# Transposing transfers for the pool columns and the memory, and a folding in blocks of 128 rows

## The diff under test

The transposes of the pool columns and of the memory leave TensorE. SyncE issues a transposing transfer for each 128 rows of w_in (128 x 384) as these have landed, and two for the normalized memory (128 x 1024 each). The pool columns then lie in three blocks of 128 rows that do not end where the groups of 96 end; pool_w is laid into a zeroed matrix with six transfers, and each bank of the folding is filled by three matmuls, of 3 x 128, 3 x 64 and 3 x 64 columns, in place of four of 96. The memory is scaled by its weight on VectorE, after the transposition. The second gate block of chunk 0 goes ahead of the folding, and ScalarE's work on the memory ahead of its copies of the pool blocks.

```diff
@@ -38,8 +38,8 @@
 
     order = [("params",), ("T", 0), ("first",), ("t", 1, 2), ("t", 1, 3)]
     order += blocks("gp", 3, 1) + blocks("q", 2, 1)
-    order += blocks("ga", 2, 1) + [("foldT",), ("in", "gc0", 0), ("fold",), ("in", "gc1", 0)] + blocks("xp", 3, 0)
-    order += [("in", "gc2", 0), ("in", "gc0", 1), ("in", "gc1", 1), ("mT",), ("in", "xp0", 1), ("in", "gc2", 1)]
+    order += blocks("ga", 2, 1) + [("in", "gc0", 0), ("in", "gc1", 0), ("fold",)] + blocks("xp", 3, 0)
+    order += [("in", "gc2", 0), ("in", "gc0", 1), ("in", "gc1", 1), ("in", "xp0", 1), ("in", "gc2", 1)]
     order += [("k",), ("v",), ("in", "xp1", 1), ("in", "xp2", 1)]
     order += [("s", 0, 0), ("in", "xc0", 0), ("in", "xc1", 0), ("s", 0, 1), ("in", "xc2", 0)]
     order += [("in", "cg0", 0), ("attn", 0), ("in", "cg1", 0), ("in", "cg2", 0)]
...
@@ -218,9 +214,10 @@
         ps = st.enter_context(nc.psum_tensor("ps_all", [128, 8, 512], F32))
 
 
-        poolw_f = xr[2][0:96, 0:384].rearrange("p (g d) -> p g d", g=4)
-        scale_f = xr[3][0:96, 0:384].rearrange("p (g d) -> p g d", g=4)
-        WT = YT[1][0:96].rearrange("p a b -> p (a b)")
+        poolw_f = xr[2][:, 0:576].rearrange("p (a n) -> p a n", a=3)
+        scale_f = xr[3][:, 0:384]
+        pws = tpost[:, 0:384].bitcast(BF16)
+        WT = YT[1][:].rearrange("p a b -> p (a b)")[:, 0:3072].rearrange("p (a r) -> p a r", a=3)
         hbm = [xr[2][:, 512 * i:512 * (i + 1)].bitcast(BF16) for i in range(2)]
         memT = xr[3][:].bitcast(BF16).rearrange("p (a m) -> p a m", a=KB)
         prew_col = pcol[:, 0:8]
...
@@ -352,46 +353,24 @@
                         e.wait_ge(s_xts, KB * (c - 2) + kb + 1)
                     if name == "xp0" and c == 0:
                         read_out(("fold", kb))
+                    if name == "gc0" and c == 0:
+                        e.wait_ge(s_win[1][kb], 16)
                     if name == "xc0" and c == 0:
                         e.wait_ge(s_win[2][kb], 16)
                     ins = e.matmul(ps[:, b, :], lhsT=weights(name, kb), rhs=xT[c % 2][:, kb, :],
                                    start=(kb == 0), stop=(kb == KB - 1))
                 ins.then_inc(s_fill[b])
 
-            def fold_transposes():
-                for g in range(4):
-                    b = take(("foldT", g))
-                    for kb in range(KB):
-                        if g == 0:
-                            e.wait_ge(s_win[1][kb], 16)
-                        o = COL["xp"] + 96 * g
-                        ins = e.transpose(out=ps[0:96, b, :].bitcast(BF16)[:, kb * 128:(kb + 1) * 128],
-                                          in_=w_in_sb[:, kb, o:o + 96], identity=ident_b[:])
-                    ins.then_inc(s_fill[b])
-
             def fold():
-                e.wait_ge(s_pws, 1)
-                for g in range(4):
-                    read_out(("foldT", g))
+                e.wait_ge(s_pws, 3)
                 for kb in range(KB):
                     b = take(("fold", kb))
-                    for g in range(4):
-                        o = ps[:, b, 0:384].rearrange("p (q g r) -> p q g r", q=3, g=4)[:, :, g, :]
-                        ins = e.matmul(o, lhsT=WT[:, g * 1024 + kb * 128:g * 1024 + (kb + 1) * 128],
-                                       rhs=pws[:, g, :].rearrange("c (r q) -> c q r", q=3), start=True, stop=True)
-                    ins.then_inc(s_fill[b])
-
-            def mem_transposes():
-                for i in range(2):
-                    e.wait_ge(s_hbm, i + 1)
-                for h in range(2):
-                    b = take(("mT", h))
-                    for kk in range(4):
-                        for i in range(2):
-                            o = kk * 256 + i * 128
-                            a = (4 * h + kk) * 128
-                            ins = e.transpose(out=ps[:, b, :].bitcast(BF16)[:, o:o + 128], in_=hbm[i][:, a:a + 128],
-                                              identity=ident_b[:])
+                    e.wait_ge(s_wt[kb], 16)
+                    o = ps[:, b, 0:384].rearrange("p (q g r) -> p q (g r)", q=3, g=4)
+                    for a, (m, n, at) in enumerate([(0, 128, 0), (32, 64, 384), (64, 64, 576)]):
+                        ins = e.matmul(o[:, :, m:m + n], lhsT=WT[:, a, kb * 128:(kb + 1) * 128],
+                                       rhs=pws[:, at:at + 3 * n].rearrange("c (m q) -> c q m", q=3),
+                                       start=(a == 0), stop=(a == 2))
                     ins.then_inc(s_fill[b])
 
             def keys():
...
@@ -399,8 +378,8 @@
                 for p in range(2):
                     b = take(("k", p))
                     for kb in range(KB):
-                        if p == 0 and kb % 4 == 0:
-                            read_out(("mT", kb // 4))
+                        if p == 0:
+                            e.wait_ge(s_mts, kb + 1)
                         ins = e.matmul(ps[:, b, 0:NM], lhsT=E[:, kb, p * 128:(p + 1) * 128], rhs=memT[:, kb, :],
                                        start=(kb == 0), stop=(kb == KB - 1))
                     ins.then_inc(s_fill[b])
...
@@ -651,29 +626,22 @@
                     query(c, p)
                 gate("ga0", c)
                 gate("ga1", c)
-            for g in range(1, 4, 2):
-                b = filled(("foldT", g))
-                e.activation(out=WT[:, g * 1024:(g + 1) * 1024], in_=ps[0:96, b, :].bitcast(BF16), func=AF.Copy).then_inc(s_read[b])
             gate("gc0", 0)
+            gate("gc1", 0)
             for kb in range(1, KB, 2):
                 b = filled(("fold", kb))
                 e.activation(out=w_in_sb[:, kb, COL["xp"]:COL["xp"] + 384], in_=ps[:, b, 0:384], func=AF.Copy).then_inc(s_read[b])
-            gate("gc1", 0)
+            for j in range(2):
+                e.wait_ge(s_mem[j], 16)
+                sumsq(xr[j][:], junk[:], ss_m[:, j:j + 1])
+            exp_table()
+            rstd(ln_m, ss_m, rstd_m, 0, 2, s_rsm)
             for j in range(3):
                 pool_in(0, j)
-                if j < 2:
-                    e.wait_ge(s_mem[j], 16)
-                    sumsq(xr[j][:], junk[:], ss_m[:, j:j + 1])
-            exp_table()
-            rstd(ln_m, ss_m, rstd_m, 0, 2, s_rsm)
             silu_table()
             gate("gc2", 0)
             gate("gc0", 1)
             gate("gc1", 1)
-            for kb in range(KB):
-                b = filled(("mT", kb // 4))
-                e.activation(out=memT[:, kb, :], in_=ps[:, b, :].bitcast(BF16)[:, (kb % 4) * 256:(kb % 4 + 1) * 256],
-                             func=AF.Copy, scale=memw_col(kb)).then_inc(s_read[b])
             pool_in(1, 0)
             gate("gc2", 1)
             for p in range(2):
...
@@ -818,14 +786,23 @@
                     e.tensor_scalar(out=xT[c % 2][:, kb, :], in0=xT[c % 2][:, kb, :], scalar1=prew_col[:, kb:kb + 1],
                                     scalar2=None, op0=ALU.mult).then_inc(s_xts)
 
+            def pool_weights_zero():
+                e.memset(xr[2][:, 0:576], 0.0).then_inc(s_pwz)
+                linked(e.memset(pws[:, 192:384], 0.0))
+
             def pool_weights():
-                e.wait_ge(s_poolw, 32)
-                e.tensor_tensor(out=pws[:], in0=poolw_f, in1=scale_f, op=ALU.mult).then_inc(s_pws)
-
-            def fold_rows():
-                for g in range(0, 4, 2):
-                    b = filled(("foldT", g))
-                    e.tensor_copy(out=WT[:, g * 1024:(g + 1) * 1024], in_=ps[0:96, b, :].bitcast(BF16)).then_inc(s_read[b])
+                e.wait_ge(s_poolw, 112)
+                after()
+                for a, at in enumerate((0, 384, 576)):
+                    e.tensor_tensor(out=pws[:, at:at + 192], in0=poolw_f[:, a, :], in1=scale_f[:, 96 * a:96 * a + 192],
+                                    op=ALU.mult).then_inc(s_pws)
+
+            def mem_weights():
+                for i in range(2):
+                    e.wait_ge(s_mt[i], 16)
+                for kb in range(KB):
+                    e.tensor_scalar(out=memT[:, kb, :], in0=memT[:, kb, :], scalar1=memw_col(kb), scalar2=None,
+                                    op0=ALU.mult).then_inc(s_mts)
 
             def fold_out():
                 for kb in range(0, KB, 2):
...
@@ -956,13 +933,14 @@
                 transposed(0, pr)
             for i in range(4):
                 input_scale(1, i)
+            pool_weights_zero()
             for pr in range(4):
                 transposed(1, pr)
             pool_weights()
-            fold_rows()
             fold_out()
+            mem_scale()
             pool_chain(0, 0)
-            mem_scale()
+            mem_weights()
             pool_chain(0, 1)
             pool_chain(0, 2)
             pool_chain(1, 0)
...
@@ -1077,7 +1055,8 @@
                     elif i < 2:
                         e.wait_ge(s_hbm, i + 1)
                     elif i == 2:
-                        filled(("mT", 1))
+                        e.wait_ge(s_mt[0], 16)
```

(37 more changed lines are left out.)

## What the kernel has to compute

```python
def hybrid_layer(x, mem, pre_w, mem_norm_w, w_in, conv_w, pool_w, pool_scale, w_kv, w_out, post_w):
    h = rmsnorm(x, pre_w)
    proj = h @ w_in                                   # 1024 -> 2816
    xc, bg, cg, gc, xp, gp, q, ga = split(proj)       # 384 384 384 384 384 384 256 256
    y_conv = bg * short_conv_causal(cg * xc, conv_w)
    y_pool = multiscale_pool(xp, pool_w, pool_scale)  # 4 groups of 96 channels, windows 2, 4, 8, 16
    y_att = memory_attention(q, rmsnorm(mem, mem_norm_w), w_kv)   # 256 memory rows, 4 heads
    y = concat([y_conv * silu(gc), y_pool * silu(gp), y_att * silu(ga)]) @ w_out
    return x + rmsnorm(y, post_w)

def multiscale_pool(u, pool_w, pool_scale):
    # for each group g: diff = (mean of the last win rows of u) - u
    mixed = einsum('bsgc,gcd->bsgd', diff, pool_w)    # a 96 x 96 matrix for each group
    return mixed.reshape(b, s, 384) * pool_scale
```

## Baseline

| | us |
|---|---|
| median of three runs (477.74 to 478.18) | 477.75 |
| the profiled execution: its own time / its span | 478.86 / 477.3 |
| TensorE (PE) busy, share of the span | 456.7, 96% |
| VectorE (DVE) busy | 332.7, 70% |
| ScalarE (ACT) busy | 259.3, 54% |
| mean busy share of the 16 DMA engines, 50 to 60 us / 60 to 70 us / from 80 us | 1.09 / 1.07 / 0.44 |
| granted TensorE clock, 30 to 40 us / from 40 us on | 0.85 / 1.00 |

### One profiled run, no edit

The page is one execution under the profiler, slowest core; times in us unless marked ns, Lnnn a source line. Parts: engine busy times, 40 slices in busy tenths (PEclk is TensorE's granted clock), DMA queues, the critical chain, the costliest instruction groups (busy, mean ns, idle before and its releaser), DMA issues.

```text
span 477.3 us, 8214 instructions; the slowest of 8 cores (473.4 to 477.3 us)
## 1 busy us (share of the span) xinstructions
PE 456.7 (96%) x2383; PEld 208.8 (44%) x2383; DVE 332.7 (70%) x501; ACT 259.3 (54%) x513; POOL 33.6 (7%) x84
## 2 busy tenths in 40 slices
PE   2779999999999999999999999999999999999995
PEld 2434645444444444444444444444444444444442
DVE  3522288898898288864998568973998558852887
ACT  4445596674744565456653756446744734436343
POOL 3910001010000000000001000000001000000000
PEclk9889999999999999999999999999999999999999
DMA  6999999738218831991239511791138121521124
GB/s 188 225 166 208 175 154 240 255 38 210 111 44 145 285 147 44 173 301 57 89 86 229 197 63 44 153 314 65 44 101 200 56 88 45 145 77 45 45 83 183
DMA packets 44989, 65.86 MB, mean 138 GB/s; under 512 B 27801, under 2 KB 30994, under 8 KB 44946
## 3 DMA queue, kind: packets, MB, share of 16 engines
q1 hardware_dynamic: 39680, 56.40, 40.0%
q0 software_dynamic: 5216, 8.91, 12.6%
q10 hardware_dynamic: 50, 0.01, 0.0%
HBM read 51.16 MB, written 16.78 MB: 142 GB/s over the span
## 4 chain that ended last, share of the span: by engine, by line
PE 92%; DMA 5%; POOL 0%; issue 0%; DVE 0%; DVEq 0%; ACT 0%; SPq 0%; ACTq 0%; POOLq 0%
PE ps_all L357 61%; PE ps_all L462 22%; DMA w_in_sb<-w_in 4%; PE ps_all L424 2%; PE ps_all L341 2%; PE ps_all L445 1%; DMA xin<-x 1%; PE ps_all L434 1%; PE ps_all L471 1%; POOL w_in_sb L1038 0%; PE ps_all L380 0%; PE ps_all L368 0%; PE ps_all L412 0%; PE ps_all L404 0%; DVE xT L810 0%
## 5 line engine op out<-in xcount | busy, mean ns | idle before, releaser
L357 PE MATMUL ps_all<-xT,w_in_sb 128*128 128x512 bf16 x1352 | 299.2, 379 | 0.2 <-DVE xT L810 0.2
L357 PEld LDWEIGHTS ps_all<-xT,w_in_sb 128*128 128x128 bf16 x1352 | 130.9, 98 | 162.5 <-issue 11.1
L462 PE MATMUL ps_all<-w_out_sb,YT 128*128 128x512 bf16 x496 | 111.5, 379 | 0.0
L918 DVE SCALAR_TENSOR_TENSOR tpost<-ps_all,rstd_y,postw_bc 128x1024 f32<-128x1024 f32 x28 | 35.9, 1281 | 59.5 <-ACT rstd_y L536 59.4
L462 PEld LDWEIGHTS ps_all<-w_out_sb,YT 128*128 128x128 bf16 x496 | 48.6, 98 | 58.5 <-issue 0.2
L528 ACT ACTIVATE junk<-ps_all 128x1024 bf16<-128x1024 f32 (+1 forms) x33 | 32.8, 994 | 59.7 <-PE ps_all L462 59.1
L923 DVE TENSOR_TENSOR xr<-tpost,xr 128x1024 f32<-128x1024 f32 x28 | 34.3, 1225 | 9.9 <-DVE tpost L918 5.0
L857 DVE SCALAR_TENSOR_TENSOR sB<-sA,wcol 128x525 f32<-128x525 f32 (+1 forms) x48 | 36.5, 760 | 5.0
L528 ACT ACTIVATE junk<-xin 128x1024 bf16<-128x1024 f32 x32 | 33.7, 1054 | 11.3 <-DMA xin<-x 10.0
L523 ACT ACTIVATE E<-ps_all 128x512 bf16<-128x512 f32 x64 | 33.1, 615 | 10.0 <-PE ps_all L424 10.0
L803 DVE TENSOR_SCALAR hb<-xin,rstd_in 128x1024 bf16<-128x1024 f32 x32 | 22.8, 760 | 14.9 <-ACT rstd_in L536 14.9
(11 more groups left out here) (97 smaller groups left out, 338.7 us busy)
## 6 DMA issues: line engine op xcount, KB each, us to landing
xin<-x SPq DMA_DIRECT2D x32, 512.0 KB, 9.1
xr<-x SPq DMA_DIRECT2D x28, 512.0 KB, 12.2
out<-xr SPq DMA_DIRECT2D x28, 512.0 KB, 2.7
w_in_sb<-w_in POOLq DMA_DIRECT2D x8, 288.0 KB, 40.4
w_in_sb<-w_in POOLq DMA_DIRECT2D x8, 224.0 KB, 15.4
w_in_sb<-w_in POOLq DMA_DIRECT2D x8, 192.0 KB, 24.6
out<-xin SPq DMA_DIRECT2D x3, 512.0 KB, 2.6
E<-w_kv POOLq DMA_DIRECT2D x1, 1024.0 KB, 35.7
```

The costliest lines, as they stand in the source:

```text
L357: ins = e.matmul(ps[:, b, :], lhsT=weights(name, kb), rhs=xT[c % 2][:, kb, :], start=(kb == 0), stop=(kb == KB - 1))
L462: ins = e.matmul(ps[:, b + half, :], lhsT=YT[c % 2][:, kb, i * 128:(i + 1) * 128], rhs=w_out_sb[:, kb, half * 512:(half + 1) * 512], start ...
L918: e.scalar_tensor_tensor(out=tpost[:].rearrange("p (a f) -> p a f", a=2), in0=ps[:, b:b + 2, :], scalar=rstd_y[:, i:i + 1], in1=postw_bc[: ...
```

## Expected

TensorE, never waiting from 39.7 us, was taken to set the end; its 2.2 us saving would be waited away behind VectorE and it would resume about 2.2 us later than before: 479.9 us, range 477.0 to 483.0.

## Measured

The edit cost 7.7% of the run time.

| | before | changed |
|---|---|---|
| median, four runs each | 477.97 us | 515.07 us |
| range of the runs | 477.74 to 478.88 | 514.34 to 516.62 |
| span of the profiled execution | 477.3 | 515.1 |
| TensorE busy / not busy in that span | 456.7 / 20.6 | 455.0 / 60.1 |

The changed kernel is slower: the ratio is 1.0765, with a 95% interval of 1.0746 to 1.0784, that is 37.1 us.

A forecast was written before the change was run, and what follows sets the result against it.

The forecast's parts named there:

- the step that failed: At the folding on TensorE: the turned pool columns should land before it starts at 53.9 us, or nearly; no wait priced.
- The memory's landing: Transposing transfers on SyncE, issued from about 62.2 us: 4.3 us to land, longer under weight loads, memory turned at 69 to 70.
- TensorE's own work: Transposes of pool columns 1.8 us and of memory 0.9 us off, folding 0.5 us on: 2.2 us less.
- VectorE's longer line: Second pooling chain starts 3.4 us later; less the 0.84 us wait and 0.4 us slack, TensorE resumes about 2.2 us later.
- The clock: A clock drop while TensorE waits for VectorE's late gate bank could add 2 us.
- The way in which I said it could end faster: Memory lands early, VectorE's delay stays under 1 us, TensorE's saving comes through: 476.0 us; chance of faster 0.17.

## Afterwards

### Why the prediction was wrong

The forecast was 479.9 us, slower by 2 us, in a range of 477.0 to 483.0. It came to 515.07 against 477.97. The direction was right and the reason for it was not: by far the largest term had been put at zero. The main cause is that the turned pool columns came late, because SyncE's small packets took turns one for one with the weight loads; TensorE waited 33.6 us for them.

**Main cause, and the step that failed.** I wrote that the turned pool columns "should land before the folding at 53.9, or nearly". The first was there when the folding began, the sixth only at about 88.8 us, and TensorE stood 33.6 us in the folding for them, out of 39.5 us more idle time in all. (The folding began at 51.5 and not at 53.9; in the kernel before it began between 50.0 and 54.0 on the eight cores, so this is no gain of the change.) I gave their landing no term. The one landing time that I had was the 4.3 us of the larger transposing transfers of the normalized x, and I carried it over, with an unpriced allowance for the memory alone. Those transfers run when the DMA engines are about half busy (0.54 from 100 to 200 us); here, in the kernel before, they are full (1.07 to 1.12 from 40 to 70 us). For the pool columns it was 19.0 us from issue to landing at the median. What happens there is shown from four sides:
- In the changed kernel, from 50 to 80 us, the DMA engines handled 1882 packets of SyncE's queue beside 1877 of the weight loads, while the loads moved as many bytes as before; from 70 to 80 us it was 444 to 444, for 0.18 MB and 1.52 MB. SyncE gets one small packet for each large one, whatever its transfer needs. The counts were as even in the plain-copy kernel (712 and 719 from 50 to 60 us).
- With the later loads held back until the pool columns had landed, the landing fell to 6.9 us and the folding ran without a wait (the kernel took 508.9 us, as the memory's transfers then met the held loads).
- With plain copies in place of the transposing transfers the wait was 29.5 us, nearly as long (the kernel 512.1 us); with the same bytes in a third of the pieces it was 11.5 us (501.4 us).
- With the memory's loads moved behind all eight transfers it was still 29.0 us (512.5 us).

The Trainium skill, "DMA: Bandwidth & Descriptors", section "Queues, rings and completion order", says that each DMA engine goes round between the queues that have work, packet by packet, and that a packet is typically 9 to 17 descriptors. The packets that the profile counts are single pieces (2048 fewer when each of the 1024 rows goes as one piece instead of three). The 1882 against 1877 agree with the taking of turns; whether a turn here was one piece or several, no run shows.

**The memory's landing.** I had it turned at 69 to 70 us, with some slowing by the loads. In the changed kernel it took 3.2 us, as the loads were over by then; but with the memory part alone on the kernel before, the transfers took 19.1 us to land, TensorE waited 13.1 us at the multiplication of the memory into keys, and the kernel took 502.1 us against 479.0. The same wrong step, hidden behind the larger one. The two costs do not add: 37 us for both parts together, 23 for this one alone, and with the loads held the loss of the pool columns (33.6 us) gave way to a wait of 26.2 us at the keys.

**TensorE's own work.** I counted 1.8 us and 0.9 us off for the transposes and 0.5 us on for the folding, 2.2 us off. The folding was mis-sized: it fills 4.05 us at the full clock where it took 2.08, so 2.0 us on and 0.7 us off in all. I had priced 768 columns for each bank at the 0.22 us of 512-column matmuls, 0.42 ns a column. The folding's own row of before, 2.08 us for 8 banks of 384 columns, has 0.68 ns a column, and the new one runs at 0.66. The row of the very operation was at hand, and the price of another was used. The pool part therefore had next to nothing to win: 1.8 us off, 2.0 on. With that part alone and the loads held back the kernel took 481.2 us against 479.2, with a wait of 2.4 us for the held weights and some 1.7 us of slower matmuls behind it.

**VectorE's longer line.** I said that the memory's normalization, put ahead of VectorE's first pooling chain, and its scaling behind that chain, would delay VectorE until TensorE waits. It does, by another road. I had it reach TensorE through a gate bank read late, at the scores of chunk 1. In the changed kernel it is the scores of chunk 0, 2.9 us (3.9 with the memory part alone), by way of three engines; with the pool part alone, the memory turned and scaled as before, there is no such wait. Here is the timeline of the changed kernel, 28 to 125 us:

```profile
114.29 0.69 DVE L848 TENSOR_TENSOR YT<-sA,sgp 128x512 bf16<-128x512 f32 x1 [0.17 <-DVE sA L844]
...
115.12 0.74 POOL L1024 COPY XP<-XP 128x16 f32<-128x16 f32 x1 [4.76 <-DVE YT L848]
...
116.00 0.60 ACT L498 ACTIVATE XP<-ps_all 128x512 f32<-128x512 f32 x1 [4.33 <-POOL XP L1024]
...
118.02 2.04 ACT L498 ACTIVATE E<-ps_all 128x512 bf16<-128x512 f32 x4
```

VectorE ends a pooling chain late, GpSimd moves the 16 columns of history behind it, ScalarE waits 4.33 us for that before it may write the next pool block, and the exponentials of the scores stand behind this in ScalarE's order. The delay was foreseen, its price of 4.4 us (2.2 waited away, 2.2 on top) was in the right order, and its place was wrong: I had followed the banks, and not the history. One size in it was off as well. The eight scalings of the memory were put at 1.4 us by half of 0.27 us for a 512-wide one; eight times half of 0.27 is 1.1 us, a 512-wide one takes 0.35 us in the kernel before, which does give 1.4, and the eight took 1.65 us.

**The clock.** I had named a drop worth 2 us. It came: the granted clock was 0.50 (1.2 GHz) from 60 to 90 us, where TensorE had 0.91 us of work in the first ten, none in the next and 1.94 us in the last. Most of this cost nothing, as there was nothing to do. The block after the 2.9 us wait took 5.21 us where the like block before it took 3.63, so 1.6 us went there. Behind the folding another 1 us went: 63 matmuls took 15.00 us, where with the loads held back 64 took 13.98.

The way in which I said it could end faster, the memory landing early and the saving coming through at 476.0, had no part in it.

### What to carry to other kernels

Work that leaves a busy engine for the DMA queues must be priced in the stretch where it will run: count its pieces, and the packets of the other queues in the same stretch, since here one small piece went for each large one. Bytes say little: a third of the pieces with the same bytes cut the wait from 29.5 to 11.5 us. A landing time read where the DMA engines are half idle does not hold where they are full, and a transfer that is late holds up the next ones, so that the cost of a second one can be hidden behind the first. Price a changed operation by its own row of before, per column, and not by a neighbour's.

### What the runs showed of the hardware

- Two queues with work shared the DMA engines packet for packet (1882 and 1877 in 30 us), although the packets differed widely in size: from 70 to 80 us 444 packets of one moved 1.52 MB and 444 of the other 0.18 MB.
- Under the loads a transposing transfer cost the consumer little more than a plain copy in pieces of 256 bytes: TensorE waited 33.6 us and 29.5 us. From issue to landing it was 19.0 and 25.9 us, but the copies were issued earlier and so stood longer in the queue.
- Under the loads the issuing engine itself was held: SyncE spent 30.57 us on four transfers, 5.48 us on the same four with the loads held back, and 16.05 us on the two of the memory among the loads, 2.62 us without them. Four plain copies in place of the 30.57 us took 11.26 us. What stands behind them is issued later: the loads of x at 81.78 us in the kernel with the memory part alone, at 65.54 in the kernel before.
- The folding's matmuls, which read every third column, took 0.68 ns a column in the kernel before and 0.66 in the new form with the loads held back, those of the input projection 0.42. Whether the stepped reading, the shape of the writing or the shorter matmuls make this was not tried.
